# Four value rows per burst on column groups of 32, eight value buffers, token rows loaded in a ring

## The chip, the cores and the metric

The kernel runs on one core of one Trainium2 chip. The metric is the device time of one execution in microseconds (us), the median of several runs. A core has five engines with a program each (PE for matrix products, DVE for vectors, ACT for scalar functions, POOL, and SP, which here only starts transfers), sixteen DMA engines that move data between HBM and the on-chip memory SBUF (128 partitions), and PSUM, eight banks of 128 x 512 f32 into which PE writes. Engines wait for each other on semaphores.

## The reference

The reference is a stack of layers on 256 tokens of width 2048: two attention layers, then a block of several mixers, and last a layer of experts. Only the last is touched here. Each token t has 128 pairs of an expert number and a gate (8 heads x 16 choices out of 16384 experts). With the f32 tables `u_tab` and `v_tab` (16384 x 2048) it computes

```
a = jnp.einsum('nd,nhkd->nhk', xb, jnp.take(u_tab, eb, axis=0))
w = gb * jax.nn.gelu(a)
out = jnp.einsum('nhk,nhkd->nd', w, jnp.take(v_tab, eb, axis=0))
```

So for every token 128 rows of 8 KB are fetched from `u_tab`, each is multiplied with the token's own row and summed, the gelu of the sum times the gate is a weight, and 128 rows of `v_tab` are added up by these weights. A norm over the result, with the layer's input added, is the output.

## The kernel before

Everything up to the experts is a chain of matrix products over streamed weights. The last of them, `wq` (64 steps s, six matmuls each), makes the queries. In each step ACT rounds a weight chunk to a high part (`split_hi_act`, L471), DVE makes the low part (`split_lo_dve`, L477) and PE multiplies (`multiply_pe`, L487 to L489). Between them, ACT and DVE cut the normalised token rows into three bf16 parts, `parts` (128 partitions x 2 x 3 x 2048), and at step 58 ACT's queue stores them to HBM as `hf_rows` with three transfers (`store_parts_act`, L2153). After the product, DVE picks the best keys (`best_keys` in steps 60 and 63, then `choose_dve`) and names the experts of the first 128 tokens; PE turns the numbers, DVE writes them to `idx` (L2415), and POOL may start.

The experts stage (`experts_pool`, `experts_pe`, `experts_act`, `experts_dve`) then runs token by token, n from 0 to 255:

- POOL issues an indirect transfer, a gather, of 128 rows of `peer_u_2` into one of four buffers `u_ring` (L2513), and one of `peer_v_2` into one of five buffers `v_ring` (L2520). Each is 128 x 8 KB = 1 MB. The gather of u for token n waits until DVE has read token n-4; that of v for token m waits until the product of token m-5 is done. In POOL's order u of token n comes ahead of v of token n-1.
- PE spreads the token's row over 128 partitions (`row_half`, L2540): a column of ones times the three parts of the row, two matmuls of 96 x 512 for each half of 1024 columns, into PSUM banks 0 to 3. It runs two tokens ahead of the products.
- DVE multiplies u with the spread row and sums, half by half (`dot`, L2631), and counts `halves_read`.
- ACT makes the weight (`weigh`, L2597 and L2599) and writes it as one column in a buffer of zeros, `column`.
- PE adds weight times v to PSUM banks 4 to 7 (`product`, L2546). The stationary operand is 128 columns wide with the weight in the token's own column, so that the token's result lands in its own partition and the other 127 get zeros added. It is four f32 matmuls per token, two ahead of and two behind the second half of the next row. Each f32 matmul is two records in the trace.

The rows come back from `hf_rows` before the stage starts: ACT loads tokens 0 to 63 to `row_ring` and tokens 64 to 255 to `rows_kept` (L2471 and L2475, three transfers each; 32 partitions for each of the three parts). At token 128 the sums of the first half are copied out to `mixture` (L2614), and its norm and its store to `out` run in the middle of the second half. SP's queue (`late_sp`) loads `gate_back`, `gate_bias` and, once the second half's numbers are there, `last_w`; after that come the four stores to `out`. At the end, PE adds the last two tokens chunk by chunk (512 columns) and `last_norm_dve` takes each chunk as it closes.

## Time and profile before

| what | us |
|---|---|
| median of three runs (lowest, highest) | 3024.97 (3022.26, 3032.24) |
| the profiled execution, its own time | 3029.28 |
| span of that execution, first to last instruction | 3027.5 |
| busy in the span: PE / DVE / ACT / POOL | 2827.8 / 1968.3 / 1112.9 / 553.0 |
| first gather issued, last gather landed (from the span's start) | 1735.21, 3010.05 |

The profile shows one execution. Busy time is a sum over stages with different limits, so it is read by stage; a matmul's record overlaps the next one's, so that a busy PE is not a PE at its peak. "Idle before" is the time in which an engine did nothing ahead of an instruction, and the releaser is what ended it. The chain of work is followed back from the last instruction, at each step to what released it.

### The profile page before, as it was taken

The page shows a single profiled execution, that of the slowest core. Times are in us where ns is not written, and L with a number is a line of the kernel's source. Part 1 is how long each engine was busy: PE and PEld are TensorE (multiplying, and loading weights), DVE is VectorE, ACT ScalarE, POOL GpSimd, SP SyncE. Part 2 cuts the span into 40 slices and gives each one's busy share as a digit, 9 for nine tenths or more (in the row PEclk, how much of TensorE's full clock was granted, in tenths as well). Part 3 has the DMA queues.
Part 4 walks back from the last instruction along what each step waited for, and adds up shares of the span by engine and source line. Part 5 has one row for each costly group of instructions (what it writes and reads, how often), then busy time and mean ns, then how long its engine had stood idle before and what let it go on. Part 6 is the DMA issues. An engine that isn't in the chain of part 4 may idle for free.

```text
span 3027.5 us, 31287 instructions
## 1 busy us (share of the span) xinstructions
PE 2827.8 (93%) x10822; PEld 1837.1 (61%) x10822; DVE 1968.3 (65%) x3591; ACT 1112.9 (37%) x2312; POOL 553.0 (18%) x629
## 2 busy tenths in 40 slices
PE   8999999999999999998899789999999989999997
PEld 6888888788888788877678533333333333333333
DVE  7788776877777867785776855555654554444444
ACT  5556555555556666444446411111111111111111
POOL 1000000000000000000000043333433343333332
PEclk9999999999999999997999899999999999999999
DMA  8667776777687766792274599999999999999997
GB/s 268 215 212 219 224 228 224 250 241 239 224 275 251 257 220 202 271 375 82 74 241 126 177 423 427 427 427 427 427 427 427 426 427 427 426 427 427 427 427 300
DMA packets 231665, 925.10 MB, mean 306 GB/s; under 512 B 19122, under 2 KB 19714, under 8 KB 152658
## 3 DMA queue, kind: packets, MB, share of 16 engines
q0 software_dynamic: 88208, 638.99, 51.2%
q1 hardware_dynamic: 139042, 270.57, 27.9%
q10 hardware_dynamic: 4258, 13.55, 1.4%
q8 instruction: 86, 1.41, 0.2%
q14 instruction: 71, 0.58, 0.1%
HBM read 916.75 MB, written 6.29 MB: 305 GB/s over the span
## 4 chain that ended last, share of the span: by engine, by line
PE 46%; DMA 39%; DVE 10%; ACT 2%; issue 2%; DVEq 1%; ACTq 0%; POOL 0%; POOLq 0%
DMA u_ring<-in_peer_u,idx 35%; PE bank L487 13%; PE bank L489 13%; PE bank L488 13%; DVE u_ring L2631 5%; DVE raw_lo L477 1%; DMA raw<-in_w_in 1%; DMA v_ring<-in_peer_v,idx 1%; DVE acc L560 1%; PE bank L863 1%; ACT hi L471 1%; PE bank L2546 1%; DMA raw<-in_w_in_ab 0%; DMA raw<-in_w_out 0%; PE bank L847 0%
## 5 line engine op out<-in xcount | busy, mean ns | idle before, releaser
L2546 PE MATMUL bank<-v_ring,column 128*128 128x512 f32 x2048 | 985.9, 604 | 104.9 <-DMA v_ring<-in_peer_v,idx 104.9
L2631 DVE CUSTOM_DVE_ANT_0 u_ring<-u_ring,bank 128x1024 f32<-128x1024 f32 x512 | 605.2, 1219 | 616.4 <-DMA u_ring<-in_peer_u,idx 612.4
L477 DVE TENSOR_TENSOR raw_lo<-raw,hi 128x512 fp32r<-128x512 f32 x1008 | 659.8, 691 | 254.0 <-ACT hi L471 251.3
L471 ACT ACTIVATE hi<-raw 128x512 fp32r<-128x512 f32 x1008 | 601.2, 628 | 457.1 <-PE bank L489 249.9
L2546 PEld LDWEIGHTS bank<-v_ring,column 128*128 128x128 f32 x2048 | 368.8, 190 | 509.3 <-issue 450.9
L487 PE MATMUL bank<-hi,xt_hi 128*128 128x512 f32 x1632 | 656.2, 402 | 22.2 <-DVE raw_lo L477 21.6
L489 PE MATMUL bank<-hi,xt_lo 128*128 128x512 f32 x1632 | 639.1, 392 | 0.0
L488 PE MATMUL bank<-raw_lo,xt_hi 128*128 128x512 f32 x1632 | 638.9, 392 | 0.0
L2597 ACT ACTIVATE act_out<-act_in,act_half 128x1 f32<-128x1 f32 x256 | 75.3, 294 | 1072.6 <-DVE act_half L2631 1064.0
L2513 POOL DMA_INDIRECT u_ring<-in_peer_u,idx x256 | 246.7, 964 | 719.4 <-DVE act_half L2631 680.0
L487 PEld LDWEIGHTS bank<-hi,xt_hi 128*128 128x128 f32 x1632 | 308.4, 189 | 94.1 <-DVE raw_lo L477 18.3
L489 PEld LDWEIGHTS bank<-hi,xt_lo 128*128 128x128 f32 x1632 | 308.1, 189 | 65.8
L488 PEld LDWEIGHTS bank<-raw_lo,xt_hi 128*128 128x128 f32 x1632 | 308.9, 189 | 60.3
L501 POOL DMA_DIRECT2D ada_ring<-in_ada_w x86 | 45.6, 530 | 1368.8 <-DVE acc L560 1160.0
L560 DVE SCALAR_TENSOR_TENSOR acc<-ada_ring,c_col,acc 128x2048 f32<-128x2048 f32 x112 | 263.4, 2352 | 19.6 <-DMA ada_ring<-in_ada_w 9.1
L2520 POOL DMA_INDIRECT v_ring<-in_peer_v,idx x256 | 241.4, 943 | 80.5 <-issue 77.8
L2540 PE MATMUL bank<-rows_kept,one_row 96*128 96x512 bf16 x768 | 229.7, 380 | 1.8 <-DVE act_in L2631 1.0
L2540 PEld LDWEIGHTS bank<-rows_kept,one_row 96*128 96x128 bf16 x768 | 75.0, 98 | 222.4 <-issue 154.4
L487 PE MATMUL bank<-hi,h_r 128*128 128x512 f32 x256 | 105.4, 412 | 0.5 <-DVE x L769 0.5
L488 PE MATMUL bank<-raw_lo,h_r 128*128 128x512 f32 x256 | 102.5, 400 | 0.0
L489 PE MATMUL bank<-hi,h_r 128*128 128x512 f32 x256 | 102.2, 399 | 0.0
L2540 PE MATMUL bank<-row_ring,one_row 96*128 96x512 bf16 x256 | 78.7, 390 | 6.2 <-DVE act_in L2631 6.1
(442 smaller groups left out, 2019.8 us busy)
## 6 DMA issues: line engine op xcount, KB each, us to landing
ada_ring<-in_ada_w POOLq DMA_DIRECT2D x86, 1024.0 KB, 6.5
raw<-in_w_in_ab SPq DMA_DIRECT2D x128, 512.0 KB, 3.8
raw<-in_w_in_c SPq DMA_DIRECT2D x128, 512.0 KB, 3.9
raw<-in_w_in SPq DMA_DIRECT2D x120, 512.0 KB, 4.3
raw<-in_w_out_ab SPq DMA_DIRECT2D x32, 512.0 KB, 4.6
raw<-in_w_out_c SPq DMA_DIRECT2D x32, 512.0 KB, 4.0
raw<-in_w_out SPq DMA_DIRECT2D x32, 512.0 KB, 4.2
raw<-in_peer_wq SPq DMA_DIRECT2D x32, 512.0 KB, 3.6
```

The lines of the kernel that those rows point to most:

```text
L471: act.activation(hi[:, c % HI, :], raw[d % RAW][:, c % KC, :], ACT.Copy).then_inc(hi_ready, 1)
L477: dve.tensor_tensor(raw_lo[d % RAW][:, c % KC, :], raw[d % RAW][:, c % KC, :], hi[:, c % HI, :].bitcast(F32), ALU.subtract).then_inc(lo_sp ...
L487: pe.matmul(o, a_hi, b_hi, start=kk == 0, stop=False, skip_group_check=True)
L488: pe.matmul(o, a_hi, b_lo, start=False, stop=False, skip_group_check=True)
L489: last = pe.matmul(o, a_lo, b_hi, start=False, stop=kk == K - 1, skip_group_check=True)
L560: done = dve.scalar_tensor_tensor(o, ada_tile(i), c_col[:, v, k:k + 1], so_far, ALU.mult, ALU.add)
L2513: pool.indirect_dma_start(u_ring[:, n % RING, :], None, A["peer_u_2"][0], bass.IndirectOffsetOnAxis(ap=idx[:, n:n + 1], axis=0)).then_inc( ...
L2520: pool.indirect_dma_start(v_ring[m % VRING][:, :], None, A["peer_v_2"][0], bass.IndirectOffsetOnAxis(ap=idx[:, m:m + 1], axis=0)).then_inc ...
L2540: last = pe.matmul(bank[:, 2 * hf + b, :], wide(one_row[0:3 * BATCH, i:i + 1], [3 * BATCH, P]), rows[:, c:c + 512], start=True, stop=True)
L2546: return pe.matmul(bank[:, 4 + c, :], column[:, m % ZRING, P - 1 - m % P:2 * P - 1 - m % P], v_ring[m % VRING][:, c * N:(c + 1) * N], star ...
L2597: act.activation(act_out[:, j:j + 1], act_in[:, j:j + 1], ACT.Gelu_apprx_tanh, bias=act_half[:, j:j + 1])
L2631: dve.tensor_tensor_reduce(u, u, bank[:, 2 * hf:2 * hf + 2, :].rearrange("p b n -> p (b n)"), 1.0, 0.0, ALU.mult, ALU.add, (act_in, act_ha ...
```

## The change

- **Products.** The value products are taken four tokens at a time. The stationary of one token has 32 columns instead of 128 and writes 32 partitions: token 4f+q goes to partitions 32q to 32q+31 of the bank. For four tokens and four chunks that is sixteen f32 matmuls, as before. They run in one burst behind the second half of the row of token 4f+6, and one count (`four_multiplied`) follows the burst; before it PE waits for the weights and the value rows of all four tokens. The last burst closes its chunks one by one.
- **Order of tokens.** So that the results land in the right partitions, the tokens are worked through in another order (`column_of`), and the rows are stored to `hf_rows` in that order. The store takes twelve transfers of 32 partitions in place of three of 128.
- **Buffers.** There are eight value buffers and eight weight columns. Gathers of v and the weights wait for the burst that read the buffer eight tokens ago.
- **Rows.** `rows_kept` is gone. ACT loads the rows of tokens 0 to 63 as six transfers. The rest comes in six groups of 32 tokens, three transfers each (32 partitions x 4 KB), on SP's queue, each group once the rows of two groups before have been spread. `last_w` is loaded after group 5, and the stores to `out` follow group 7.
- **Middle.** The sums of the first half are copied out after the weight of token 130 instead of 128.

```diff
-        column = const("column", [P, ZRING, 256])
+        column = const("column", [P, VRING, 64])
@@ store_parts_act
             for i in range(3):
-                act.dma_start(hf_rows[i].rearrange("(t p) d -> p t d", p=P), parts[:, :, i, :]).then_inc(hf_stored, 16)
+                for q in range(4):
+                    act.dma_start(hf_rows[i].rearrange("(t p q) d -> q p t d", q=4, t=T)[q], parts[32 * q:32 * q + 32, :, i, :]).then_inc(hf_stored, 16)
@@ late_rows_act
-            act.wait_ge(hf_stored, 48)
-            for i in range(3):
-                act.dma_start(row_ring[BATCH * i:BATCH * (i + 1), :, :], hf_rows[i, 0:2 * BATCH, :].rearrange("(g p) d -> p g d", p=BATCH)).then_inc(rows_landed[0], 16)
-            act.wait_ge(keys_scored, T * WQ["n"])
-            act.wait_ge(keys_kept, 1)
-            for i in range(3):
-                act.dma_start(rows_kept[BATCH * i:BATCH * (i + 1), :, :], hf_rows[i, 2 * BATCH:S, :].rearrange("(g p) d -> p g d", p=BATCH)).then_inc(rows_landed[1], 16)
+            act.wait_ge(hf_stored, 16 * 12)
+            for g in range(2):
+                for i in range(3):
+                    act.dma_start(row_ring[BATCH * i:BATCH * (i + 1), g, :], hf_rows[i, BATCH * g:BATCH * (g + 1), :]).then_inc(rows_landed[g], 16)
@@ late_sp
-            sp.wait_ge(idx_ready, 2)
-            sp.dma_start(last_w[:, :], A["norm_final_2"].partition_broadcast(P)).then_inc(aux_landed, 16)
+            for g in range(2, S // BATCH):
+                sp.wait_ge(half_spread, 2 * BATCH * (g - 1))
+                for i in range(3):
+                    sp.dma_start(row_ring[BATCH * i:BATCH * (i + 1), g % 2, :], hf_rows[i, BATCH * g:BATCH * (g + 1), :]).then_inc(rows_landed[g % 2], 16)
+                if g == 5:
+                    sp.wait_ge(idx_ready, 2)
+                    sp.dma_start(last_w[:, :], A["norm_final_2"].partition_broadcast(P)).then_inc(aux_landed, 16)
+        def column_of(n):
+            return n // P * P + n % 4 * 32 + n % P // 4
@@ experts_pool
                     if m >= VRING:
-                        pool.wait_ge(pair_multiplied, read(m - VRING))
+                        pool.wait_ge(four_multiplied, (m - VRING) // 4 + 1)
@@ experts_pe
-            def product(m, c):
-                first, end = m % P == 0, m % P == P - 1
-                return pe.matmul(bank[:, 4 + c, :], column[:, m % ZRING, P - 1 - m % P:2 * P - 1 - m % P], v_ring[m % VRING][:, c * N:(c + 1) * N],
-                                 start=first, stop=end, skip_group_check=True)
+            def products(f, c):
+                for q in range(4):
+                    m = 4 * f + q
+                    i = m % P // 4
+                    last = pe.matmul(bank[32 * q:32 * q + 32, 4 + c, :], column[:, m % VRING, 31 - i:63 - i], v_ring[m % VRING][:, c * N:(c + 1) * N],
+                                     start=i == 0, stop=i == 31, skip_group_check=True)
+                return last
+            def wait_four(f):
...
+                if f == P // 4:
+                    pe.wait_ge(mixture_taken, 2)
+                for m in range(4 * f, 4 * f + 4):
+                    pe.wait_ge(weight_made, m + 1)
+                    pe.wait_ge(v_landed[m % VRING], 16 * (m // VRING + 1))
...
-            for n in range(S - 2):
+            for n in range(S):
                 row_half(n + 2, 0)
-                pair_of(n, 0)
...
                 row_half(n + 2, 1)
-                pair_of(n, 1)
+                if n % 4 == FOUR_AT and n > FOUR_AT:
+                    f = n // 4 - 1
+                    wait_four(f)
+                    for c in range(4):
+                        last = products(f, c)
+                    last.then_inc(four_multiplied, 1)
+            wait_four(S // 4 - 1)
             for c in range(4):
-                for m in LAST_PAIR:
-                    if c == 0:
-                        wait_weights(m)
-                    last = product(m, c)
-                last.then_inc(chunk_closed, 1)
+                products(S // 4 - 1, c).then_inc(chunk_closed, 1)
@@ experts_act
-                if n >= ZRING:
-                    act.wait_ge(pair_multiplied, read(n - ZRING))
+                if n >= VRING:
+                    act.wait_ge(four_multiplied, (n - VRING) // 4 + 1)
...
-                if n == P:
+                if n == P + 2:
+                    act.wait_ge(four_multiplied, P // 4)
```

## Rows read from the trace of the kernel before

**Rows 1.** Page, part 2: bytes moved by DMA in 40 equal slices of the span.

```profile
GB/s 268 215 212 219 224 228 224 250 241 239 224 275 251 257 220 202 271 375 82 74 241 126 177 423 427 427 427 427 427 427 427 426 427 427 426 427 427 427 427 300
```

**Rows 2.** Busy time by stretch: window, us, PE, PEld, DVE, ACT, POOL, PEclk, DMA share, GB/s.

```profile
2600.00:2700.00 100.00, 92.76 (x247) 37.34 (x245) 48.93 (x83) 11.78 (x40) 37.82 (x41) 1.00 1.01 427
```

**Rows 3.** Chain that ended last, experts stage: start us, us, what.

```profile
2251.67 16.96 DMA u_ring<-in_peer_u,idx
...
2271.29 18.18 DMA u_ring<-in_peer_u,idx
...
2292.14 18.19 DMA u_ring<-in_peer_u,idx
...
2470.84 20.74 DMA u_ring<-in_peer_u,idx
```

**Rows 4.** Timeline of SP's queue in the experts stage: start us, us, what.

```profile
2283.44 0.36 SPq L2483 DMA_DIRECT2D last_w<-in_norm_final  x1
2480.39 544.32 SPq L2787 DMA_DIRECT2D out<-x  x4
```

**Rows 5.** Timeline of ACT around the store of the rows.

```profile
1692.89 1.75 ACTq L2153 DMA_DIRECT2D hf_rows<-parts  x3
1694.74 0.63 ACT L471 ACTIVATE hi<-raw 128x512 fp32r<-128x512 f32 x1 [3.20 <-issue]
1696.23 1.67 ACT L471 ACTIVATE hi<-raw 128x512 fp32r<-128x512 f32 x3
```

**Rows 6.** Timeline of DVE and POOL, from the end of wq to the first gather.

```profile
1696.90 1.29 DVE L477 TENSOR_TENSOR raw_lo<-raw,hi 128x512 fp32r<-128x512 f32 x2 [0.80 <-ACT hi L471]
...
1706.00 0.17 DVE L2424 TENSOR_TENSOR one_row<-eye_sb 128x32 bf16<-128x32 f32 x1
...
1735.21 1.00 POOL L2513 DMA_INDIRECT u_ring<-in_peer_u,idx  x1 [29.84 <-DVE idx L2415]
```

**Rows 7.** Instructions by line: duration in ns min/median/max, first and last start.

```profile
L2153 ACTq DMA_DIRECT2D hf_rows<-parts x3: 448/487/752, 1692.9 to 1693.9; - x3
L2471 ACTq DMA_DIRECT2D row_ring<-hf_rows x3: 341/448/451, 1715.9 to 1716.7; - x3
```

**Rows 8.** Stretch in which only the rows load to SBUF (columns of rows 2).

```profile
1718.00:1720.00 2.00, 2.00 (x6) 0.59 (x4) 1.78 (x14) 1.15 (x2) 0.00 (x0) 1.00 1.04 217
...
1724.00:1726.00 2.00, 0.00 (x0) 0.00 (x0) 1.74 (x5) 0.00 (x0) 0.00 (x0) 0.50 1.03 203
```

**Rows 9.** Timeline of one token in the experts stage, PE, PEld and DVE.

```profile
2104.54 0.60 PE L2540 MATMUL bank<-rows_kept,one_row 96*128 96x512 bf16 x2
...
2104.97 1.88 PE L2546 MATMUL bank<-v_ring,column 128*128 128x512 f32 x4
2105.08 1.22 DVE L2631 CUSTOM_DVE_ANT_0 u_ring<-u_ring,bank 128x1024 f32<-128x1024 f32 x1 [2.38 <-DMA u_ring<-in_peer_u,idx]
2105.41 0.19 PEld L2546 LDWEIGHTS bank<-v_ring,column 128*128 128x128 f32 x1 [0.24 <-issue]
2105.84 0.19 PEld L2546 LDWEIGHTS bank<-v_ring,column 128*128 128x128 f32 x1 [0.24 <-issue]
...
2107.37 0.08 DVE L2631 DVE_READ_ACCUMULATOR2_ANT act_half<- 128x1 f32 x1
```

**Rows 10.** Timeline of the end, PE and DVE.

```profile
3010.18 7.94 PE L2546 MATMUL bank<-v_ring,column 128*128 128x512 f32 x14 [1.35 <-DMA v_ring<-in_peer_v,idx]
...
3016.45 0.69 DVE L2682 TENSOR_TENSOR xe<-bank,m_row 128x512 f32<-128x512 f32 x1 [0.26 <-PE bank L2546]
...
3018.16 0.69 DVE L2682 TENSOR_TENSOR xe<-bank,m_row 128x512 f32<-128x512 f32 x1 [0.26 <-PE bank L2546]
```

**Rows 11.** Busy time by stretch at the end (columns of rows 2).

```profile
2998.00:2999.00 1.00, 1.00 (x3) 0.52 (x4) 0.00 (x0) 0.42 (x2) 0.00 (x0) 1.00 0.97 410
...
3005.00:3006.00 1.00, 1.00 (x5) 0.49 (x4) 0.82 (x1) 0.00 (x0) 0.00 (x0) 1.00 0.06 25
...
3012.00:3013.00 1.00, 1.00 (x2) 0.35 (x2) 0.93 (x2) 0.00 (x0) 0.00 (x0) 0.50 0.00 0
```

More of the change, by code:

```diff
@@ L30 @@
 PH, PK, NK = 8, 16, 128
-RING, VRING, ZRING = 4, 5, 6
+RING, VRING = 4, 8
 BATCH = 32
@@ L253, in bass_hybrid_stack_kernel @@
         act_out = const("act_out", [P, 8])
-        column = const("column", [P, ZRING, 256])
+        column = const("column", [P, VRING, 64])
         row_ring = const("row_ring", [P, 2, D], BF16)
         assert cursor[0] <= m_row1_at
-        rows_kept = at("rows_kept", [P, 6, D], H_AT + 16384, BF16)
         gate_back = at("gate_back", [P, D], H_AT + 40960)
@@ L261, in bass_hybrid_stack_kernel @@
         u_ring = at("u_ring", [P, RING, D], WS_AT)
-        v_ring = [at(f"v_ring{i}", [P, D], o) for i, o in enumerate((H_AT, H_AT + 8192, H_AT + 40960, H_AT + 49152, H_AT + 57344))]
+        v_ring = [at(f"v_ring{i}", [P, D], o) for i, o in enumerate([H_AT + 8192 * i for i in range(8)])]
         mixture = at("mixture", [P, D], XT_AT)
@@ L301, in bass_hybrid_stack_kernel @@
         gate_kept, gate_landed, gate_multiplied, gate_taken = (sem(n) for n in ("gate_kept", "gate_landed", "gate_multiplied", "gate_taken"))
-        columns_cleared, weight_made, pair_multiplied, chunk_closed, mixture_taken = (sem(n) for n in ("columns_cleared", "weight_made", "pair_multiplied", "chunk_closed", "mixture_taken"))
+        columns_cleared, weight_made, four_multiplied, chunk_closed, mixture_taken = (sem(n) for n in ("columns_cleared", "weight_made", "four_multiplied", "chunk_closed", "mixture_taken"))
         lists_cast, names_spread, experts_named, numbers_turned, numbers_ready = (sem(n) for n in ("lists_cast", "names_spread", "experts_named", "numbers_turned", "numbers_ready"))
@@ L2504, in experts_pool @@
         def experts_pool(pool):
-            pool.wait_ge(hf_stored, 48)
+            pool.wait_ge(hf_stored, 16 * 12)
             pool.memset(column[:, :, :], 0.0).then_inc(columns_cleared, 1)
@@ L2530, in row_half @@
                     return
-                if n == 0 and hf == 0:
-                    pe.wait_ge(rows_landed[0], 48)
-                if n == 2 * BATCH and hf == 0:
-                    pe.wait_ge(rows_landed[1], 48)
+                if i == 0 and hf == 0:
+                    pe.wait_ge(rows_landed[g % 2], 48 * (g // 2 + 1))
                 if n:
                     pe.wait_ge(halves_read, 2 * n + hf - 1)
-                rows = row_ring[0:3 * BATCH, g, :] if g < 2 else rows_kept[0:3 * BATCH, g - 2, :]
+                rows = row_ring[0:3 * BATCH, g % 2, :]
                 for b in range(2):
@@ L2542, in row_half @@
                 last.then_inc(half_spread, 1)
-            def product(m, c):
-                first, end = m % P == 0, m % P == P - 1
-                return pe.matmul(bank[:, 4 + c, :], column[:, m % ZRING, P - 1 - m % P:2 * P - 1 - m % P], v_ring[m % VRING][:, c * N:(c + 1) * N],
-                                 start=first, stop=end, skip_group_check=True)
-            def wait_weights(m):
-                pe.wait_ge(weight_made, m + 1)
-                pe.wait_ge(v_landed[m % VRING], 16 * (m // VRING + 1))
-            def pair_of(m, hf):
-                if m == 0:
-                    pe.wait_ge(gate_taken, 1)
-                if m == P:
-                    pe.wait_ge(mixture_taken, hf + 1)
-                if hf == 0:
-                    wait_weights(m)
-                product(m, 2 * hf)
-                product(m, 2 * hf + 1).then_inc(pair_multiplied, 1)
+            def products(f, c):
[6 more added lines that the diff above has]
+            def wait_four(f):
+                if f == 0:
+                    pe.wait_ge(gate_taken, 1)
+                if f == P // 4:
[3 more added lines that the diff above has]
+                    pe.wait_ge(v_landed[m % VRING], 16 * (m // VRING + 1))
             gate_row_pe(pe)
@@ L2598, in weigh @@
                 act.drain()
-                act.activation(column[:, n % ZRING, P - 1:P], act_out[:, j:j + 1], ACT.Copy, scale=gate_t[:, n:n + 1]).then_inc(weight_made, 1)
+                act.activation(column[:, n % VRING, 31:32], act_out[:, j:j + 1], ACT.Copy, scale=gate_t[:, column_of(n):column_of(n) + 1]).then_inc(weight_made, 1)
             act.wait_ge(idx_ready, 1)
```

12 lines of the change are left out of this document (5 added, 7 removed).

## The prediction

> **What bounds the kernel now.** I read the slices of the page first. From slice 25 to slice 39 the core moves 426 or 427 GB/s without a break, and in no long stage before that does it come near [rows 1]. That is the experts stage: the first gather goes out at 1735.21 [rows 6] and the last value product starts at 3010.18 [rows 10], so it is 1275 us of the 3027.5. The table of stretches says the same from inside: in 100 us the DMA engines are busy 1.01 of the time at 427 GB/s, PE 92.76 and DVE 48.93 us [rows 2]. PE looks almost as full as DMA, so I turned to the chain of waits, which decides between the two. Four tokens take 2271.29 - 2251.67 = 19.62 us on it, and 16.96 of them are one gather of u, from issue to landing [rows 3]; no product of PE is in it. The bytes agree: eight gathers of 1.0486 MB at 427 GB/s are 19.65 us. So the stage is bound by the bytes that the DMA engines move. Two rows show what extra bytes cost there. `last_w`, 1.05 MB from another queue, goes out at 2283.44 [rows 4], and the two gathers around it take 18.18 and 18.19 in place of 16.96, together 2.45 us more [rows 3]; 1.05 MB at 427 GB/s is 2.46. The store of the first half goes out at 2480.39 [rows 4] and its gather takes 20.74 [rows 3]. A transfer put into this stage is paid in full, whatever queue it comes from.
>
> **What the change does, part by part.** I name the parts that move the end first.
>
> *Rows loaded inside the stage.* Six groups of three transfers of 32 x 4 KB are 2.36 MB. Before, they are loaded ahead of the first gather, while DVE still names experts, and nothing waits for them. After, they lie in the saturated stage. At the gathers' rate they cost 2.36 MB / 427 = 5.5 us. But where only these rows load, all engines are busy (1.04 and 1.03) at 217 and 203 GB/s, half the rate [rows 8]. If the DMA engines lose as much time on them inside the stage, it is 2.36 / 217 = 10.9 us. A gain is excluded, since bytes are added to full engines. Gathers run between these packets and write all partitions, so that I take neither end but the middle, 8.2 us. This is the largest term, and the one I know least. The Trainium skill (SBUF — State Buffer, "Door 1: The DMA port swizzle") explains the half rate: partitions 0 to 63 reach only eight of sixteen ports, which carry 27.2 GB/s each. By that page two of the three copies share the even ports; as an estimate, a group puts 32.8 KB on each of them, 1.2 us, so that this term would be 7.2 us and the sum one less. SP's waits for spread rows cost nothing: a group is asked for 32 tokens, 157 us, ahead of its use. Behind these waits on SP stand `last_w`, which now goes out near token 128 and is wanted at 148, and the store of the first half, which moves from token 148 to 192, still far from the end.
>
> *Twelve stores in place of three.* ACT issues them inside the product `wq`. One costs ACT's queue 448 to 487 ns in the middle, and 341 to 451 where the transfer has the new shape [rows 7]. Nine more at 0.448 are 4.0 us; with the ends 0.341 and 0.752 it is 3.1 to 6.8, and no gain is possible. Three take ACT from 1692.89 to the next rounding at 1694.74 [rows 5], so that this one would begin at 1698.8. Who waits for it? DVE stands idle 0.80 us for ACT's `hi` at 1696.90 already [rows 6], so the low parts of steps 59 and 60 come 4.0 us later, and behind them in DVE's program come `best_keys` and, without another wait that reaches so far, the whole choice of experts from 1706.00 to the numbers for which POOL has waited 29.84 us at 1735.21 [rows 6]. PE's product ends later too, but by less, since PE has steps in hand when ACT starts to issue, and DVE, later still, does not notice. So the first gather and all that follows moves by 4.0 us. I also expect the stores themselves, from 32 partitions, to land later, near the half rate of rows 8: 3.1 MB at 217 GB/s is 14.5 us. The `gate_back` load on SP, POOL's clearing of `column` and the first row loads stand behind that. They then come by about 1712 to 1720, and the first row is spread only after 1735, so that costs nothing; without that cover each us would count.
>
> *Products in bursts.* No row shows two products at once in the array, so the burst is bounded from both sides. A record follows the other after 2105.84 - 2105.41 = 0.43 us [rows 9] and a product has two. Sixteen one behind the other take 32 x 0.43 = 13.8 us, all four tokens at once 8 x 0.43 = 3.4. I take 6.9: the two records of a product use the same columns and so follow each other, while the second can run beside the next token's first. The burst stands on PE ahead of the row of token 4f+7, for which DVE waits. A row half takes PE 0.60 us and a token takes DVE from 2105.08 to 2107.45, 2.4 us [rows 9]. Around a burst PE and DVE need: burst, 0.6 for the first half row, three tokens of 2.4, and 1.1 from the last read until the next row is spread, together burst + 8.9. As long as that is under 19.62 DMA stays the bound, so up to a burst of 10.7 us. At 6.9 the sum is 15.8, and the cost in the stage is nothing. On POOL, v of token 4f+8 now waits for the burst, and u of 4f+10 stands behind it. That is up to 1.1 + 6.9 = 8.0 us without an issue, but a gather lands 16.96 us after its issue [rows 3], nearly all of it spent behind other gathers, so that the engines have work for about twice as long. ACT's weights wait for the burst too, and for the copy at token 130; the weights are wanted one burst later. The eight buffers gain nothing: u's four set the depth of the queue, and it was never empty [rows 2].
>
> *The end.* The last value rows release the products. Before, 14 records take 7.94 us [rows 10]: 14 x 0.43 = 6.0, and 1.9 more because PE had waited and was granted half its clock, 0.50, that is 1.2 GHz [rows 11]. After, PE waits at least as long. With pairs overlapping there are 16 record times, 6.9 + 1.9 = 8.8, so 0.9 later. With four at once, DVE's 1.72 us per chunk (3016.45 to 3018.16 [rows 10]) decides: 1.7 + 3 x 1.72 = 6.9, so 1.1 sooner. One by one it is 15.7, 7.7 later. I take +0.9.
>
> *The sum.* 8.2 + 4.0 + 0.9 = +13.1 us on the profiled execution's own 3029.28 (span 3027.5 and 1.8 around it), so 3042.4. That execution was 4.3 above the median of the runs, so on the median 3024.97 + 13.1 = 3038.
>
> **The rivals.** *First: the columns don't share the array, and PE becomes the bound.* Here the change does not do what it says. The burst is 13.8, the round of PE and DVE 13.8 + 8.9 = 22.7 us against 19.62, so 3.1 us for each of some 62 bursts, 190 us, with 7.7 at the end and 12.2 from the other terms: 3235. A PE that falls to half its clock between bursts comes to the same 13.8 with pairs. For it speaks that no row shows sharing; against it that the records of rows 9 are already packed behind each other, and a burst has four separate sets of columns. The Trainium skill (TensorE: Matmul & The Clock Gate, "Part 3: Packing small matmuls — row/col tiling") gives 2.38 times for three column tiles; by it the burst would be an estimated 5.8 us and this rival falls. No run here shows it yet.
>
> *Second: not slower, since one DMA engine alone sets the end.* At 2998 the share is still 0.97, and at 3005 it is 0.06, one of sixteen, and stays there until the last landing at 3010 [rows 11]. So fifteen engines are about 5 us ahead at the end. If the late one is late from work of its own, and takes little of the rows, then what the rows cost the fifteen is hidden up to these 5 us; the point from which it decides is a cost of the rows under about 5 us more than that engine's own share. Then the rows cost 8.2 - 5 = 3.2 and the total is +8.1: 3033, or 3030 with the rows at the gathers' rate. Against it speaks that all sixteen are busy in rows 8, so that the late one carries rows too.
>
> **How the numbers follow.** About 0.3%, 9.1 us, is what a measurement of this kernel can tell from no change. The forecast, +13.1, has 0.66; with its bounds it goes from 3.1 + 5.5 - 1.1 = 7.5 to 6.8 + 10.9 + 0.9 = 18.6. The first rival has 0.14, the second 0.16, and 0.04 are left for a gain that I don't see: nothing in the stage is idle except engines that DMA waits for. Faster by over 0.3%: 0.04. Slower: 0.14 and nine tenths of 0.66, 0.73. Within: 0.16 and the rest, 0.23. For the range I leave out the first rival and the gain. It goes from 3028, the second rival less 2 for the spread of the runs (3022 to 3032), to 3050, the upper bound 3044 and 6 for that spread.
>
> **What would show it.** The stretches of the stage should still read 427 GB/s at 1.00 busy, and a gather's landing should stretch by 0.9 to 1.8 us, three transfers on SP ahead of it, at six places about 157 us apart: under 0.9 the row term is wrong, over 1.8 too. The first gather should be issued near 1739.2; at 1735 the stores were hidden. The burst's length stands in the records of its sixteen products: over 10.7 us, and the releaser of DVE's dots becomes PE instead of DMA, which would mean the first rival. GB/s clearly under 427 with a short burst would mean that POOL's wait lets the queue run dry, which I put at nothing. A time under 3026 would mean that the stage was not bound as I read it.

## The result and the profile after

The changed kernel took 3059.35 us (median of three runs, 3057.08 to 3068.50) against 3024.97: a ratio of 1.0112, 95% interval 1.009 to 1.0133. In more rounds of the unedited kernel (the last experiment) it was 1.0081, 1.006 to 1.0102. It is slower, as forecast, but by more than the 13.1 us of the sum and outside the range.

I cut each profiled execution at three places whose rows the traces hold: the end of DVE's last `parts`, the first gather's issue, and the start of the last products, which wait for the last value rows.

| profiled execution | start to parts | parts to first gather | first gather to last products | to the end | span |
|---|---|---|---|---|---|
| before | 1692.86 | 42.35 | 1274.97 | 17.32 | 3027.5 |
| after | 1695.96 | 51.95 | 1291.62 | 15.77 | 3055.3 |
| difference | +3.10 | +9.60 | +16.65 | -1.55 | +27.8 |

The code of the first column is the same in all kernels here. It lies between 1684.66 and 1699.10 in their fourteen profiles, so its 3.10 us tell nothing of the change. The other three columns add up to 24.7.

The page after: TensorE clock, bytes moved in 40 slices, and the group of value gathers on POOL (busy, mean ns of one, idle before and its releaser). Rows 1 answer to the second line.

```profile
PEclk9999999999999999997899866666666666666666
...
GB/s 267 214 214 227 221 238 224 247 247 239 224 254 251 280 199 217 294 354 26 112 200 152 135 427 427 418 427 418 427 419 427 419 427 402 427 416 424 427 425 318
...
L2526 POOL DMA_INDIRECT v_ring<-in_peer_v,idx x256 | 241.5, 943 | 390.0 <-PE bank L2554 323.3
```

The stage still runs at 427 GB/s, but every second slice or so dips to 402 to 419. POOL now waits 323 us for bursts. The table of stretches shows what a dip is (columns of rows 2):

```profile
2500.00:2600.00 100.00, 54.73 (x236) 10.68 (x236) 47.30 (x78) 11.19 (x38) 38.03 (x39) 0.67 1.01 408
2600.00:2700.00 100.00, 58.50 (x242) 11.46 (x242) 48.54 (x83) 11.78 (x40) 37.45 (x40) 0.67 1.01 426
```

The upper stretch holds group 6 of the rows, the lower one none. DMA is busy 1.01 in both, yet moves 408 GB/s with the rows. So the engines are not idle there, they are slow. Shorter stretches take the dip apart. First the changed kernel: group 6 moving, then 32 us in which no rows move.

```profile
2552.00:2557.00 5.00, 0.86 (x2) 0.11 (x2) 0.52 (x3) 0.59 (x2) 1.88 (x2) 0.53 1.02 326
2558.00:2590.00 32.00, 18.27 (x72) 3.41 (x74) 13.40 (x23) 3.53 (x12) 10.28 (x11) 0.61 1.02 387
```

Then the same group in the second profile of the same kernel (experiment 12):

```profile
2545.00:2550.00 5.00, 1.02 (x2) 0.11 (x2) 0.04 (x1) 0.59 (x2) 1.88 (x2) 0.50 1.03 305
2550.00:2590.00 40.00, 23.80 (x96) 4.69 (x96) 19.63 (x33) 4.71 (x16) 14.94 (x16) 0.67 1.01 426
```

While a group moves, about five us, the rate falls to some 300 GB/s. Behind it the rate is back, in experiment 12 at every group. In the first profile it stays at 387 for 32 us more, which costs 32 x (427 - 387) / 427 = 3.0 us. I call this a lasting dip. It begins with a group of rows in all three profiles that have one (this one, experiment 3 and experiment 7), out of five with three transfers for a group; why it lasts, no run shows. The trace also has a record of each DMA packet, one piece of a transfer. A gather's packet of 8 KB takes 309 ns in the stage, 431 on average while rows move, and 336 to 345 in the lasting dip. A row's packet of 4 KB takes 215 ns, so that a group's own packets are 96 x 215 / 16 = 1.3 us on sixteen engines. On top of that the rows slow the gathers beside them.

PE is busy 58.50 us in place of 92.76 and its granted clock is 0.67 in place of 1.00 [rows 2]; the DMA-bound stretch pays nothing for it.

The chain after, which rows 3 answer to: the gathers of u longer than 18 us in the experts stage. Rows go out at 1906, 2064, 2225, 2387, 2549 and 2713 (groups 2 to 7), `last_w` at 2389 behind group 5, and the first half's store at 2714 behind group 7.

```profile
1913.87 18.52 DMA u_ring<-in_peer_u,idx
2052.80 20.54 DMA u_ring<-in_peer_u,idx
...
2213.83 19.14 DMA u_ring<-in_peer_u,idx
2235.63 18.12 DMA u_ring<-in_peer_u,idx
...
2395.62 20.73 DMA u_ring<-in_peer_u,idx
...
2542.51 19.72 DMA u_ring<-in_peer_u,idx
2564.89 19.03 DMA u_ring<-in_peer_u,idx
...
2705.76 22.16 DMA u_ring<-in_peer_u,idx
```

A gather took 16.96 us before, and up to 17.9 now and then with nothing beside it. Group 2 stretches its gather by 18.52 - 16.96 = 1.6, inside my bounds of 0.9 to 1.8 us; group 3 by 3.6, group 4 two gathers by 2.2 + 1.2, and group 6 two by 2.8 + 2.1, the second of them in the lasting dip. The mean over the six groups is 16.65 / 6 = 2.8.

ACT around the store, and who waits (rows 5 and 6 answer to it):

```profile
1695.99 11.33 ACTq L2153 DMA_DIRECT2D hf_rows<-parts  x12
1707.43 0.63 ACT L470 ACTIVATE hi<-raw 128x512 fp32r<-128x512 f32 x1 [12.79 <-issue]
1708.09 0.69 DVE L476 TENSOR_TENSOR raw_lo<-raw,hi 128x512 fp32r<-128x512 f32 x1 [9.72 <-ACT hi L470]
...
1747.91 1.00 POOL L2519 DMA_INDIRECT u_ring<-in_peer_u,idx  x1 [36.93 <-DVE idx L2415]
```

Twelve stores hold ACT's queue for 11.33 us in place of 1.75 [rows 5]. DVE waits 9.72 us for ACT where it waited 0.80 [rows 6].

A burst in the middle of the stage, and the last products with DVE's four chunks behind them (rows 9 and 10 answer to these):

```profile
2607.57 4.99 PE L2554 MATMUL bank<-v_ring,column 128*32 128x512 f32 x32
...
2612.88 0.93 POOL L2526 DMA_INDIRECT v_ring<-in_peer_v,idx  x1 [5.11 <-PE bank L2554]
...
3039.53 5.76 PE L2554 MATMUL bank<-v_ring,column 128*32 128x512 f32 x32 [5.80 <-DMA v_ring<-in_peer_v,idx]
3041.52 0.69 DVE L2687 TENSOR_TENSOR xe<-bank,m_row 128x512 f32<-128x512 f32 x1 [4.62 <-PE bank L2554]
...
3044.60 0.68 DVE L2687 TENSOR_TENSOR xe<-bank,m_row 128x512 f32<-128x512 f32 x1
```

Thirty-two records take 4.99 us where one behind the other they would take 13.8. Stretches inside that burst (columns of rows 2):

```profile
2608.00:2609.00 1.00, 1.00 (x8) 0.20 (x4) 0.00 (x0) 0.00 (x0) 0.00 (x0) 0.50 0.99 418
...
2611.00:2612.00 1.00, 1.00 (x16) 0.24 (x8) 0.44 (x2) 0.40 (x2) 0.00 (x0) 1.00 0.97 410
```

PE was busy for 5.8 of the 14.5 us before the burst. It is granted 0.50, that is 1.2 GHz, for nearly three us of it, and 1.00 in the last two.

### The profile page after: what moved, and what is told of

It is laid out like the page before. It is cut to its first block, busy times and chain, and to the rows that moved or that the text cites. A ratio compares the mean times of both kernels' runs of the same rounds, so it can differ in the third digit from the quotient of the medians.

```text
span 3055.3 us, 31317 instructions
## 1 busy us (share of the span) xinstructions
PE 2410.2 (79%) x10822; PEld 1517.8 (50%) x10822; DVE 1968.9 (64%) x3591; ACT 1113.8 (36%) x2312; POOL 549.9 (18%) x629
## 4 chain that ended last, share of the span: by engine, by line
PE 45%; DMA 38%; DVE 11%; ACT 2%; issue 2%; DVEq 1%; ACTq 1%; POOL 0%; POOLq 0%
DMA u_ring<-in_peer_u,idx 36%; PE bank L486 13%; PE bank L488 13%; PE bank L487 13%; DVE u_ring L2636 5%; DMA raw<-in_w_in 1%; DVE raw_lo L476 1%; DVE acc L559 1%; PE bank L862 1%; ACT hi L470 1%; DMA v_ring<-in_peer_v,idx 1%; PE bank L1033 1%; PE bank L846 0%; PE bank L1480 0%; PE bank L1797 0%
## 5 line engine op out<-in xcount | busy, mean ns | idle before, releaser
L2545 PE MATMUL bank<-row_ring,one_row 96*128 96x512 bf16 x1024 | 418.1, 512 | 546.6 <-DVE act_in L2636 499.4
L2545 PEld LDWEIGHTS bank<-row_ring,one_row 96*128 96x128 bf16 x1024 | 69.0, 105 | 890.1 <-DVE act_in L2636 611.2
L2554 PE MATMUL bank<-v_ring,column 128*32 128x512 f32 x2048 | 334.0, 811 | 5.8 <-DMA v_ring<-in_peer_v,idx 5.8
L2554 PEld LDWEIGHTS bank<-v_ring,column 128*32 128x32 f32 x2048 | 75.5, 146 | 259.3 <-issue 210.0
L2604 ACT ACTIVATE column<-act_out,gate_t 128x1 f32<-128x1 f32 x256 | 75.4, 294 | 18.0 <-issue 0.3
```

The lines of the kernel that those rows point to most:

```text
L2545: last = pe.matmul(bank[:, 2 * hf + b, :], wide(one_row[0:3 * BATCH, i:i + 1], [3 * BATCH, P]), rows[:, c:c + 512], start=True, stop=True)
L2554: last = pe.matmul(bank[32 * q:32 * q + 32, 4 + c, :], column[:, m % VRING, 31 - i:63 - i], v_ring[m % VRING][:, c * N:(c + 1) * N], start ...
```

## The experiments

Unless the text says otherwise, a kernel is the changed one with the edit shown; `...` marks what is left out of an edit. Experiments 6 to 9 were executed once each, so that only their columns are read.

**1. The stores on another queue.** SP issues the same twelve transfers, behind the last weight load.

```diff
-                if s == PART_AT + 4 * NG + 8:
-                    store_parts_act(act)
...
             stream_sp(sp, plan["wq"])
+            store_parts_act(sp)
             late_sp(sp)
```

> The twelve stores of the rows are issued from SP's queue, which has no weights left to load, in place of ACT's. Theory: ACT's queue was held 11.33 us by them, and all that follows in DVE's choice of experts moved with it. From the end of the last low part of the rows (DVE, the instruction that the stores wait for) to the first gather it was 42.4 us before and 52.0 after the change; it should be 40.5 to 42.5 here, the gather stage unchanged at about 1291.5, and the time about 10 us under the changed kernel's 3059, so 3048 to 3050. Rival: the later start comes from elsewhere (the later landing of the stores, on which gate_back and the first rows wait); then it stays near 52 us and the time near 3059.

Parts to first gather fell from 51.95 to 41.24 us, under the 42.35 of before. The twelve issues still take 11.5 us, on a queue that nobody waits for. The stage took 1288.25, 3.4 less than in the first profile, of which 3.0 are the lasting dip that this one does not have. The whole is 1.0048 of before (1.0034 to 1.0061). So the term of the stores is ACT's time alone: the twelve narrow transfers still go out, and `gate_back`, which waits for their landing, goes out 14.8 us behind the parts where it was 11.1 before, and that costs nothing.

**2. No rows loaded in the stage.** Tokens from 64 on are computed with the rows of the first 64.

```diff
                 sp.wait_ge(half_spread, 2 * BATCH * (g - 1))
-                for i in range(3):
-                    sp.dma_start(row_ring[BATCH * i:BATCH * (i + 1), g % 2, :], hf_rows[i, BATCH * g:BATCH * (g + 1), :]).then_inc(rows_landed[g % 2], 16)
...
```

> The changed kernel without the loads of token rows 64 to 255 inside the experts stage (left out: those tokens are computed with the rows of the first 64). Theory: the row loads alone make the stage longer; from first gather issued to last gather landed it should be back at 1275 us (1291.5 with the loads), and the time 16 us under 3059, so about 3043. Rival: the bursts of products and POOL's wait for them cost a part of it; then the stage stays at 1281 to 1285 and the time at 3049 to 3053.

The first gather's issue and the start of the last products:

```profile
1744.04 1.00 POOL L2517 DMA_INDIRECT u_ring<-in_peer_u,idx  x1 [37.13 <-DVE idx L2415]
...
3018.97 5.62 PE L2552 MATMUL bank<-v_ring,column 128*32 128x512 f32 x32 [5.98 <-DMA v_ring<-in_peer_v,idx]
```

3018.97 - 1744.04 = 1274.93, and before it is 1274.97. Bursts, eight buffers, POOL's waits and the order of tokens together cost the stage nothing. All of its 16.65 us are the row loads, 3.0 of them in the lasting dip. The ratio is 1.0035 (1.002 to 1.0049).

**3. The kernel before, with the rows in the ring.** Products, buffers and the three stores stay as before; only the rows come in groups inside the stage.

```diff
+            for g in range(2, S // BATCH):
+                sp.wait_ge(half_spread, 2 * BATCH * (g - 1))
+                for i in range(3):
+                    sp.dma_start(row_ring[BATCH * i:BATCH * (i + 1), g % 2, :], hf_rows[i, BATCH * g:BATCH * (g + 1), :]).then_inc(rows_landed[g % 2], 16)
...
```

> The kernel before with one part of the change alone: the rows of tokens 64 to 255 come through the ring on SP's queue, three transfers of 32 partitions for each group of 32 tokens. Products, stores and buffers as before. Theory: the stage grows by the same 16 us, from 1274.8 to about 1291, the first gather stays where it was, and the time is about 3041. Rival (the rows cost what the half rate gives, 10.9 us at most, and the rest belongs to the bursts): stage 1280 to 1286, time 3030 to 3036.

```profile
1729.00 1.00 POOL L2515 DMA_INDIRECT u_ring<-in_peer_u,idx  x1 [29.88 <-DVE idx L2415]
...
3019.92 6.25 PE L2546 MATMUL bank<-v_ring,column 128*128 128x512 f32 x14 [1.33 <-DMA v_ring<-in_peer_v,idx]
```

The stage is 1290.92: +15.95 without a burst in the kernel. A lasting dip is part of it, 18 us at 378 GB/s behind group 3, or 2.1 us. The ratio is 1.0052 (1.0034 to 1.007). Before the first gather nothing changed, 42.35 again. The end has the old fourteen records, but in 6.25 us where they took 7.94 [rows 10], and is as short as after the change, 15.58.

**4. One transfer of 96 partitions for a group.** `hf_rows` holds a token's three parts side by side, so that the three transfers of 32 partitions become one with the same bytes.

```diff
-                for i in range(3):
-                    sp.dma_start(row_ring[BATCH * i:BATCH * (i + 1), g % 2, :], hf_rows[i, BATCH * g:BATCH * (g + 1), :]).then_inc(rows_landed[g % 2], 16)
+                sp.dma_start(row_ring[0:3 * BATCH, g % 2, :], hf_rows[BATCH * g:BATCH * (g + 1), :, :].rearrange("n i d -> (n i) d")).then_inc(rows_landed[g % 2], 16)
...
```

> The changed kernel with hf_rows laid out so that the three parts of a row follow each other; a group of 32 tokens then loads as one transfer over 96 partitions with the same bytes, in place of three over 32. Theory: it is the 32-partition shape that makes the loads dear (2.4 to 2.8 us for each group); at the gathers' rate a group costs 0.92, so 0.9 to 1.3 is expected, the stage shrinks from 1291.5 to 1280 to 1283, and the time is about 9 us under 3059. Rival: any transfer of 4 KB packets on a second queue disturbs the gathers, whatever partitions it writes; then the stage and the time stay as they are.

The stage took 1284.90, +9.93 or 1.66 us a group, in place of 16.65 (13.6 without the lasting dip). That is more than the 0.9 to 1.3 that I expected, and the rival, no change, is out. The ratio is 1.0061 (1.0043 to 1.0079). The same bytes cost less in one wide transfer; whether by its width or by its being one and not three, this edit does not separate.

**5. Both edits, 1 and 4.**

> The changed kernel with both edits at once: the twelve stores on SP's queue behind the last weight load, and each group of rows as one transfer of 96 partitions. My theory now: the two terms lie in different places and add. From the end of the parts to the first gather 41.2 us (as with the stores on SP alone), from the first gather to the last landing 1284.8 (as with 96 partitions alone), so against the kernel before -1.1 + 9.9 - 1.5 = +7.3, about 3032. A rival: the place of the stores and the loads share a cause (stores that land late push the first row loads), and then the stage gains nothing from the second edit: 1288 or more, 3036 to 3040.

41.26 us to the first gather and 1285.45 in the stage, as each edit alone. The terms lie in different places and add. The ratio is 1.0036 (1.0017 to 1.0056), 11 us where the columns give 8.2.

**6. The same bytes over 128 partitions.** Each group is one transfer of 128 x 3 KB into a spare buffer; tokens from 64 on are computed with the rows of the first 64.

```diff
-                for i in range(3):
-                    sp.dma_start(row_ring[BATCH * i:BATCH * (i + 1), g % 2, :], hf_rows[i, BATCH * g:BATCH * (g + 1), :]).then_inc(rows_landed[g % 2], 16)
+                if g > 2:
+                    sp.wait_ge(aside_landed, 16 * (g - 2))
+                sp.dma_start(aside[:, :], hf_rows[(g - 2) // 3].rearrange("(h p q) d -> h p (q d)", h=2, q=1)[(g - 2) % 2][:, 0:1536]).then_inc(aside_landed, 16)
...
```

> The changed kernel, but each of the six groups is one transfer of the same 393 KB over 128 partitions (3 KB each) into a spare buffer; the tokens from 64 on are computed with the rows of the first 64 tokens. If the number of partitions sets the price, a group costs its bytes: 393 KB at 427 GB/s is 0.92 us, six are 5.5, and the stage takes 1274.8 + 5.5 = 1280.3. Rival: a second queue among the gathers costs time of its own, whatever the shape, as much as with 96 partitions, 1.66 a group: 1284.8. Under 1276: the bytes are free as well, and the price was only the shape.

```profile
1736.96 1.00 POOL L2522 DMA_INDIRECT u_ring<-in_peer_u,idx  x1 [37.27 <-DVE idx L2417]
...
3016.64 6.55 PE L2557 MATMUL bank<-v_ring,column 128*32 128x512 f32 x32 [5.01 <-DMA v_ring<-in_peer_v,idx]
```

The stage is 1279.68: +4.7, or 0.79 us a group, a little under the 0.92 of its bytes at 427 GB/s. So a group costs 0.8, 1.7 or 2.2 to 2.8 us on 128, 96 or three times 32 partitions. A second queue among the gathers costs nothing of its own. The stretches in which group 6 moves, in experiment 4 and here, answer to the 305 and 326 GB/s of three times 32:

```profile
2551.00:2555.00 4.00, 1.03 (x2) 0.13 (x2) 0.14 (x2) 0.59 (x2) 1.87 (x2) 0.50 1.03 340
```

```profile
2536.00:2540.00 4.00, 0.60 (x3) 0.13 (x2) 1.78 (x3) 0.20 (x1) 2.00 (x3) 0.73 1.01 422
```

The mean packet of a gather takes 393 ns while rows move in experiment 4 and 310 here, against 309 in the rest of the stage. With 128 partitions the rows leave the gathers as fast as they were.

**7. Twelve stores of 128 partitions.** ACT still issues twelve transfers of 262 KB, now 128 partitions x 2 KB each. The rows then stand in token order, so that tokens are computed with each other's rows.

```diff
-                    act.dma_start(hf_rows[i].rearrange("(t p q) d -> q p t d", q=4, t=T)[q], parts[32 * q:32 * q + 32, :, i, :]).then_inc(hf_stored, 16)
+                    t, cols = q // 2, slice(q % 2 * 1024, q % 2 * 1024 + 1024)
+                    act.dma_start(hf_rows[i, t * P:(t + 1) * P, cols], parts[:, t, i, cols]).then_inc(hf_stored, 16)
```

> The changed kernel, its twelve stores still on ACT and of 256 KB each, but of 128 partitions x 2 KB (the rows then stand in token order, so that tokens are computed with each other's rows). If ACT's issue waits for earlier transfers to move their data, faster transfers hold it for less: 256 KB at 427 GB/s is 0.61 us, twelve are 7.4, and the time from the end of the parts to the first gather is about 48 us in place of 52. If each transfer costs the queue about 1 us whatever its shape, 52 as before. If the issue takes 0.45 us as in the kernel before, 46.

Parts to first gather is 48.40, and the issues hold ACT for 7.80 us in place of 11.33. So it is not a fixed price for each transfer; it fits that ACT's queue is held while earlier data moves, for which I expected 48 and 7.4. This execution's stage was 1304.45. Nearly all of that is a lasting dip, from group 2 to group 3:

```profile
1905.00:2076.00 171.00, 93.21 (x382) 17.82 (x382) 82.02 (x183) 18.26 (x62) 58.04 (x62) 0.66 1.01 387
```

It costs 171 x (427 - 387) / 427 = 16.0 us. With the lasting dips taken off, the five stages with three transfers for a group come out alike: 1288.6 (first profile), 1288.3 (experiment 1), 1288.9 (3), 1288.4 (here) and 1288.6 (12). So the rows as such cost 13.3 to 13.9 us, 2.2 to 2.3 a group, and what is above that is lasting dips.

**8. Four stores,** of 32 partitions and 786 KB each, with the loads of experiment 4.

```diff
-            for i in range(3):
-                for q in range(4):
-                    act.dma_start(hf_rows[i].rearrange("(t p q) d -> q p t d", q=4, t=T)[q], parts[32 * q:32 * q + 32, :, i, :]).then_inc(hf_stored, 16)
+            for q in range(4):
+                act.dma_start(hf_rows.rearrange("(t p q) i d -> q p t (i d)", q=4, t=T)[q], parts[32 * q:32 * q + 32, :, :, :].rearrange("p t i d -> p t (i d)")).then_inc(hf_stored, 16)
...
```

> The changed kernel with each group of rows as one transfer of 96 partitions (as in that run) and the stores on ACT as four transfers of 32 partitions and 786 KB each, in place of twelve of 262 KB. If ACT is held by the bytes that still have to move, it is held as long as with twelve, about 11 us, and the time from the end of the parts to the first gather stays at 52. If it is held only once some three transfers are under way, the fourth waits for one at most: 4 x 0.45 = 1.8 us and up to 2 to 3 for the fourth, 43 to 46 us. The stage takes 1284.8 in either case.

46.20 us, and 1284.84 in the stage. The issues by line (min/median/max ns), after, in experiment 7 and here:

```profile
L2153 ACTq DMA_DIRECT2D hf_rows<-parts x12: 368/1000/1334, 1696.0 to 1706.1; - x12
```

```profile
L2154 ACTq DMA_DIRECT2D hf_rows<-parts x12: 333/555/1150, 1691.7 to 1698.9; - x12
```

```profile
L2152 ACTq DMA_DIRECT2D hf_rows<-parts x4: 422/1288/2474, 1699.1 to 1702.2; - x4
```

The issues hold ACT for 5.57 us here. The first two to four of each are short and later ones are not: after, 0.37, 0.45 and 0.59 us, then 0.68 to 1.33; here 0.42 and 0.45, then 2.13 and 2.47. They are held neither by all the bytes that still have to move (then four would take as long as twelve) nor by their count alone (then experiment 7 would take as long as the changed kernel). What exactly fills up stays open.

**9. All four tokens on the same 32 partitions.** Nothing can run side by side; the sums of four tokens are added together in the first 32 partitions.

```diff
-                    last = pe.matmul(bank[32 * q:32 * q + 32, 4 + c, :], column[:, m % VRING, 31 - i:63 - i], v_ring[m % VRING][:, c * N:(c + 1) * N],
-                                     start=i == 0, stop=i == 31, skip_group_check=True)
+                    last = pe.matmul(bank[0:32, 4 + c, :], column[:, m % VRING, 31 - i:63 - i], v_ring[m % VRING][:, c * N:(c + 1) * N],
+                                     start=i + q == 0, stop=i + q == 34, skip_group_check=True)
```

> The changed kernel, but the products of all four tokens write the same 32 partitions, so that nothing runs side by side; the sums of four tokens are added together in the first partitions of the quarter. This tests the price and the point of my first rival. If it was the four separate column groups that made the burst short (5.0 us in the changed kernel), the 32 records now follow each other: 32 x 0.43 = 13.8 us, the round of PE and DVE is 13.8 + 8.9 = 22.7 us against 19.62 of the bytes, PE becomes the releaser, and the stage is 3.1 x 62 = 190 us longer than the bytes alone: 1275 + 16 + 190, about 1465 to 1480. If instead 32 columns are cheap by themselves, the burst stays near 5 us and the stage near 1291.

Two bursts, a dot behind the first, and a stretch of the stage:

```profile
2596.54 15.18 PE L2554 MATMUL bank<-v_ring,column 128*32 128x512 f32 x32
...
2612.41 1.22 DVE L2636 CUSTOM_DVE_ANT_0 u_ring<-u_ring,bank 128x1024 f32<-128x1024 f32 x1 [12.22 <-PE bank L2545]
...
2620.44 15.18 PE L2554 MATMUL bank<-v_ring,column 128*32 128x512 f32 x32
```

```profile
2600.00:2700.00 100.00, 86.09 (x196) 18.99 (x195) 40.72 (x73) 14.68 (x39) 30.93 (x32) 0.85 0.84 341
```

A round is 2620.44 - 2596.54 = 23.90 us, the burst 15.18 and the rest 8.7, where I had 8.9. PE is the releaser and DMA falls to 0.84. The stage is 1561.18, +286, more than the 190 of my first rival: each of 62 rounds costs 4.3 us in place of 3.1, since a burst that begins at half the clock (0.61 from 2596 to 2600, 1.00 from there) takes 15.18 and not 13.8, and some 20 us of the 286 I did not follow. So the separate columns make the burst short. That a burst of 15.18 makes PE the bound, and that the rest of the round is 8.7, agrees with the prediction's point of 10.7 us; no burst near that length was run.

**10 and 11. The kernel before, with fewer bytes in the stage.** If extra bytes are what costs, taking some out of the kernel before should pay. In both, SP issues the three stores, and the first half's output is stored once the last value rows have landed. In 11, also, `last_w` is loaded ahead of the first gather, into the place of the fifth value buffer.

```diff
...
+                if done == 1 and t == 0:
+                    sp.wait_ge(v_landed[(S - 1) % VRING], 16 * ((S - 1) // VRING + 1))
                 sp.wait_ge(scaled, done)
```

In 11 also:

```diff
-RING, VRING, ZRING = 4, 5, 6
+RING, VRING, ZRING = 4, 4, 6
...
-        last_w = at("last_w", [P, D], XT_AT + 16384)
+        last_w = at("last_w", [P, D], H_AT + 57344)
...
-            sp.wait_ge(idx_ready, 2)
             sp.dma_start(last_w[:, :], A["norm_final_2"].partition_broadcast(P)).then_inc(aux_landed, 16)
```

> The kernel before with two edits that the other runs point to: the three stores of the rows on SP's queue (ACT goes on rounding), and the store of the first half's output held until the last value rows have landed, when the DMA engines are idle anyway. By the price of extra bytes in the full stage the second takes 2.6 us out of the stage: 1274.8 to 1272.2; the first takes 42.35 to about 41.2. Together -3.7 us, a ratio of 0.9988, at the edge of what can be measured. If the bytes of the output were not paid in full, the stage stays at 1274.8. If the held store delays the three stores behind it, the tail grows from 17.4 by up to 2.6 and nothing is won.

> The same, and last_w is loaded ahead of the first gather, into the place of the fifth value buffer, so that four value buffers are left. The bytes of last_w, 2.45 us, leave the stage: 1272.2 to 1269.8, and the time is 6.1 us under the kernel before, a ratio of 0.998. The rival: with four value buffers a gather of v waits for the product of four tokens ago, which comes some 3 us after the read that u waits for, and the queue runs dry: GB/s under 427 in the stage, and the stage longer than 1272.

The stage is 1272.06 and 1269.74, 2.9 and 5.2 us under before; both sizes are as expected. The time is 1.0001 of before (0.9985 to 1.0017) for 10, which tells nothing, and 0.9976 (0.9963 to 0.999) for 11. SP's stores save 0.3 us where I expected 1.1; three transfers held ACT for 1.75 us only [rows 5]. The stage and the end of 11:

```profile
2600.00:2700.00 100.00, 92.70 (x246) 37.23 (x245) 47.70 (x81) 11.78 (x40) 38.30 (x41) 1.00 1.01 427
...
2998.00:3000.00 2.00, 2.00 (x6) 0.95 (x5) 1.67 (x3) 0.71 (x2) 0.00 (x0) 1.00 0.93 389
```

Four value buffers keep the stage at 427 GB/s, and the held store moves at 2998 to 3000, beside PE's last products. Version 11 is the fastest kernel here, 0.24% under the one before.

**12. The changed kernel again, unedited, in more rounds.**

> The changed kernel without any edit, timed in more rounds. The stages of the traces account for +9.6 ahead of the first gather, +16.6 in the stage and -1.5 at the end, 24.7 us, a ratio of 1.0082. The first measurement, with three runs, gave 1.0112 (34 us). If the other 9 us are spread of the time ahead of the choice of experts, whose code the change leaves alone and which differs by 14 us between the profiles of these kernels, the ratio comes out near 1.008 now. If the change costs something that the stages do not show, it stays near 1.011.

1.0081 (1.006 to 1.0102), which is 24.5 us of 3025. Its columns are 52.03, 1288.56 and 15.82: +9.7, +13.6 and -1.5, together 21.8. So the stages account for the change to within 3 us, inside the interval (18 to 31 us). That the first measurement was high by the spread of what lies ahead is likely, but not shown.

## Why the prediction missed

*What bounds the kernel.* Right. Bytes put into the stage are paid, bytes taken out are won back (experiments 10 and 11), and bursts are free (experiment 2). The store of the first half gave 2.9 us back (experiment 10), a little more than its bytes at 427 GB/s, 2.5.

*Rows loaded inside the stage: the step that failed most.* I took the middle of two bounds, 8.2 us, and measured 13.3 to 16.7 (experiments 1, 12 and 3 and the first profile: 13.3, 13.6, 16.0, 16.7); without lasting dips it is 13.3 to 13.9. The kind was right: a narrow transfer costs more than its bytes, and in experiments 4 and 6 the same bytes in another form cost less. What failed was the upper bound, 10.9: I had drawn it from rows 8, where only these rows load, and counted the engines' time on the rows at half rate. It put nothing down for the gathers beside them. Among gathers a group costs 2.2 to 2.8 us, against 1.8 by that rate, since the gathers' own packets slow from 309 ns to 421 to 441 in the five profiles. Two things change at each step, width and number of transfers in experiment 4, width and packet size from there to experiment 6, so that it stays open which of them counts, and by which part of the path the gathers slow. The Trainium skill (SBUF — State Buffer, "Door 1: The DMA port swizzle") gives 27.2 GB/s for a port and eight even ports for partitions 0 to 63; an estimate from these figures is 1.2 us a group, for 96 partitions in one transfer and for three times 32 alike. The runs agree with its order, 128 partitions ahead of fewer, and not with its size, 1.7 and 2.2 to 2.8.

*Twelve stores.* I priced an issue at the 0.448 us that three transfers on an empty queue showed [rows 7], 4.0 in all with bounds 3.1 and 6.8; the first gather came 9.6 later. An issue costs that only while the queue has little under way, here the first three; then it costs about 1.0. The path that I named, ACT's `hi`, DVE's low parts, the choice of experts, was right, as DVE's 9.72 us show. So was the cover of the late landing. The Trainium skill (DMA: Bandwidth & Descriptors, "Issuing engines are not separate DMA queues") calls the time on the sequencer to start a DMA usually small beside the DMA itself; here twelve in a row took 11.33 us, and experiment 1 won all of it back by moving them to another engine's queue.

*Products in bursts.* Free, as I said, but with a shorter burst than mine: 4.6 to 5.9 us in seven bursts of one stretch (2565 to 2692), not 6.9. All four tokens run at once, for which I had 3.4 at the full clock; the half clock of its first three us makes it about 5. By my own sign, a rate under 427 with a short burst, the dips to 402 would have meant that POOL's wait (323 us on the page) lets the queue run dry. It does not: DMA is busy 1.01 in the dips, they stand in experiment 3 without a burst, and experiment 2 with bursts and without rows has the stage of before.

*The end.* I had +0.9; the profiles show -1.55. In both of them PE is granted half its clock at the first of these products (0.50), as I had assumed, but the last burst takes 5.76 us (the row at 3039.53) where I had 8.8, for the same reason as in the stage. It is no gain to count on: experiments 3, 10 and 11 have the products of before, are granted the full clock there, and end as short, 15.58 to 15.64. So the 1.9 us for the half clock [rows 11] seem to belong to the one execution of the kernel before that was profiled, and not to its code.

*The sum.* By the columns, rows 16.65 - 8.2 = 8.4 short, stores 5.6 short, the end 2.4 too much: 11.6, which is 24.7 - 13.1. By the longer measurement (experiment 12), 24.5 us on 3024.97, the time would be 3049.5, at the upper end of the range; its columns, 21.8, are still 8.7 above the sum.

*The rivals.* The first, columns that don't share, is refuted by the 4.99 us; its price was 190 for 286 (experiment 9), which fits its point and does not locate it. The second, a late engine that hides the rows, had them at 3.2 us, and experiment 2 has them at 16.7. The tail in which DMA's share is 0.06 or so, one engine of sixteen, lasts about 4 us with the rows and without them, so that I see nothing hidden in it.

## What to carry to other kernels

In a stage that is bound by DMA, price an extra transfer by its shape among the other traffic, not by its bytes or by its rate alone: 393 KB cost 0.8 us on 128 partitions and 2.2 to 2.8 on three times 32, and most of what is above the bytes falls on the gathers beside them. Price a row of issues on a computing engine by what the queue takes when it is filled, and put them on a queue for which nobody waits. Where an engine is not the bound, making it faster buys nothing; moving bytes out of the bound stage does, even a 1 MB load and a 1 MB store.

## What I had not expected of the hardware

- Twelve transfers of 262 KB from 32 partitions hold the issuing queue 11.33 us on ACT and 11.5 on SP, from 128 partitions 7.80, four of 786 KB 5.57, three of 1 MB from 128 partitions 1.75 [rows 5].
- While three loads of 32 partitions move, about five us, the rate of the full DMA stage falls from 427 to some 300 GB/s (326 and 305 above) at a busy share of 1.02 and 1.03, and the gathers' packets take 421 to 441 ns in place of 309. One load of 96 partitions leaves 340 GB/s, one of 128 leaves 422.
- In three of five profiles with such loads the rate then stayed at 378 to 387 GB/s, for 18, 32 and 171 us, with no rows moving and the busy share at 1.01 to 1.02. None of the eight other profiles of a stage bound by DMA has such a stretch. Why is open.
- Four column groups of f32 products run side by side: 32 records in 4.99 us against 15.18 on one group, the one at a mean granted clock of about 0.7 and the other mostly at 1.00.
